# Gain rows of a third transformer layer: by memory instead of by products with broadcast columns

### What is the reference?

```python
mod = (c_act @ w_ada + b_ada)[:, None, :]
sh_m, sc_m, ga_m, sh_f, sc_f, ga_f = jnp.split(mod, 6, axis=-1)
h = _rms_norm(x, g_pre_mix) * (1.0 + sc_m) + sh_m
y = _hybrid_mixer(h, ...)
x = x + ga_m * _rms_norm(y, g_post_mix)
h = _rms_norm(x, g_pre_ffn) * (1.0 + sc_f) + sh_f
x = x + ga_f * _rms_norm(_swiglu(h, w_gate_up, w_down), g_post_ffn)
```

### What does the change do?

TensorE transposes the 16 columns at once to 16 rows on 16 partitions of one bank. ScalarE copies these to a new tile `grow`. GpSimd's queue writes the 2048 values to an internal tensor in memory and, behind the wait and the power of the key-value norm, reads them back with a stride of 0 over the partitions, so that each of the 128 gets both rows. VectorE waits for this read before the first gated residual.

```diff
@@ the plan of PSUM banks
             elif stage == "gains":
-                for v in range(2):
-                    for h in range(2):
-                        aside(("G", v, h), "act")
+                aside(("G",), "act")
@@ TensorE
             def gain_rows():
 
                 pe.wait_ge(ev("mod"), 1)
-                for v in range(2):
-                    for h in range(2):
-                        b = claim(("G", v, h))
-                        for c in range(4):
-                            k = 4 * h + c
-                            ins = mm(ps[:, b, c * P:(c + 1) * P], aff[:, 2 + v, k:k + 1].broadcast_to([P, P]), ident, start=True, stop=True)
-                        fill(ins, ("G", v, h))
+                b = claim(("G",))
+                fill(nc.tensor.transpose(ps[0:16, b, 0:P], aff[:, 2:4, :].rearrange("p v k -> p (v k)"), ident), ("G",))
@@ ScalarE
-            def gain_rows():
-
-                act.wait_ge(ev("resid", 1, 2), 4)
-                for v in range(2):
-                    for h in range(2):
-                        copy(lnb[:, v, 512 * h:512 * h + 512], ps[:, U.bank[("G", v, h)], :], ("G", v, h))
...
                     elif stage == "gains":
-                        gain_rows()
+                        copy(grow[:, :], ps[0:16, U.bank[("G",)], 0:P], ("G",))
@@ VectorE
             def add_gated(L, unit, v, t):
 
+                if unit == "y" and t == 0:
+                    dve.wait_ge(s_gain_in, 16)
@@ GpSimd
+            wait_done(gp, ("G",))
+            gp.dma_start(gain_dram.rearrange("v (k p) -> (v k) p", p=P), grow[:, :]).then_inc(s_gain_out, 16)
             power(rs[:, :, 0:1], va[:, :, 0:1], ev("var_ckv"), 1, ev("rstd_ckv"))
+            gp.wait_ge(s_gain_out, 16)
+            gp.wait_ge(ev("resid", 1, 2), 4)
+            gp.dma_start(lnb[:, :, :], bass.AP(gain_dram.tensor, gain_dram.offset, [[0, P], [D, 2], [1, D]])).then_inc(s_gain_in, 16)
```

More of the change, by code:

```diff
@@ L645, in program @@
         bias_dram = nc.dram_tensor("bias_rows", [A_H + B_H, 384], F32, kind="Internal").ap()
+        gain_dram = nc.dram_tensor("gain_rows", [2, D], F32, kind="Internal").ap()
         raw = sb("raw", [P, NRAW, SLOTW])
@@ L725, in program @@
         hb = sb("hb", [P, 2])
+        grow = sb("grow", [16, P])
         kblk = sb("kblk", [P, 32])
@@ L759, in program @@
         s_lora = sem("s_lora")
+        s_gain_out, s_gain_in = sem("s_gain_out"), sem("s_gain_in")
         s_w1 = [sem(f"s_w1_{v}") for v in range(2)]
```

### What does the profiler show before the change?

How to read it: one execution, slowest core, us unless ns; L and a number is a source line. 1 busy time by engine, 2 the same in 40 slices (tenths; PEclk the granted TensorE clock), 3 DMA queues, 4 the chain that set the end, 5 groups by cost and what they waited for, 6 DMA issues and landing times.

```text
span 1049.0 us, 14488 instructions
## 1 busy us (share of the span) xinstructions
PE 992.4 (95%) x5600; PEld 847.5 (81%) x5600; DVE 715.4 (68%) x1276; ACT 511.3 (49%) x897; POOL 47.9 (5%) x70
## 2 busy tenths in 40 slices
PE   6999989999999999998999999889988979999997
PEld 5878778888888898777888888788776768888886
DVE  3665677787886665677888787746777366666543
ACT  3455525555432346634555543345375265655531
POOL 5100020000000200011000000100000000000000
PEclk9999999999999999999999999989999989999999
DMA  8642429978694563245988776645221127666541
GB/s 290 212 140 81 121 60 301 262 221 269 212 360 137 158 191 121 82 121 162 293 242 253 257 294 229 186 148 161 82 79 42 41 68 214 186 177 198 192 171 40
DMA packets 191700, 184.97 MB, mean 176 GB/s; under 512 B 7131, under 2 KB 161014, under 8 KB 191633
## 3 DMA queue, kind: packets, MB, share of 16 engines
q1 hardware_dynamic: 188576, 175.85, 54.0%
q0 software_dynamic: 2768, 7.87, 2.5%
q10 hardware_dynamic: 288, 0.33, 0.1%
HBM read 182.97 MB, written 1.06 MB: 175 GB/s over the span
## 4 chain that ended last, share of the span: by engine, by line
PE 77%; DVE 12%; ACT 6%; issue 2%; POOL 1%; DMA 1%; SPq 0%; DVEq 0%; POOLq 0%; ACTq 0%
PE ps L1089 24%; PE ps L1041 15%; PE ps L1091 10%; DVE wl L1784 3%; PE ps L1019 3%; PE ps L1021 3%; PE ps L1020 3%; PE ps L1418 2%; ACT wh L1530 2%; PE ps L1124 2%; ACT probs L1554 2%; PE ps L1088 2%; PE ps L1177 1%; PE ps L1155 1%; PE ps L996 1%
## 5 line engine op out<-in xcount | busy, mean ns | idle before, releaser
L1089 PE MATMUL ps<-xhl,wh 128*128 128x512 f32 (+1 forms) x1040 | 359.2, 399 | 3.7 <-DVE xhl L1802 2.3
L1784 DVE TENSOR_TENSOR wl<-raw,wh 128x2048 fp32r<-128x2048 f32 (+5 forms) x140 | 303.5, 2170 | 84.2 <-ACT wh L1530 83.7
L1530 ACT ACTIVATE wh<-raw 128x2048 fp32r<-128x2048 f32 (+5 forms) x140 | 254.2, 1816 | 162.6 <-PE ps L1041 102.5
L1091 PE MATMUL ps<-xhl,wl 128*128 128x256 f32 (+1 forms) x910 | 255.2, 280 | 0.0
L1089 PEld LDWEIGHTS ps<-xhl,wh 128*128 128x128 f32 x1040 | 190.1, 191 | 38.6 <-DVE xhl L1802 2.6
L1091 PEld LDWEIGHTS ps<-xhl,wl 128*128 128x128 f32 x910 | 174.6, 192 | 5.2
L1717 ACT ACTIVATE scratch<-scratch 128x256 f32<-128x256 f32 x66 | 27.6, 418 | 144.1 <-DVE scratch L1875 144.1
L1875 DVE TENSOR_TENSOR scratch<-ps,scratch 128x256 f32<-128x256 f32 x132 | 55.7, 422 | 55.1 <-ACT scratch L1711 55.1
L1019 PE MATMUL ps<-wh,xhl 128*128 128x384 f32 (+4 forms) x204 | 74.9, 367 | 8.2 <-DVE xhl L1802 3.2
L1554 ACT ACTIVATE probs<-probs,mn 128x128 f32<-128x128 f32 (+1 forms) x128 | 56.7, 444 | 45.8 <-DVE mn L2019 45.7
L1041 PE MATMUL ps<-wh,gh 128*128 128x512 f32 x240 | 74.6, 392 | 0.0
(11 more groups left out here) (285 smaller groups left out, 1475.6 us busy)
## 6 DMA issues: line engine op xcount, KB each, us to landing
raw<-in_w_down SPq DMA_DIRECT2D x33, 1024.0 KB, 5.0
adaw<-in_w_ada SPq DMA_DIRECT2D x24, 1024.0 KB, 7.6
raw<-in_w_gate SPq DMA_DIRECT2D x44, 512.0 KB, 4.1
raw<-in_w_up SPq DMA_DIRECT2D x44, 512.0 KB, 5.5
raw<-in_w_gate_up SPq DMA_DIRECT2D x44, 512.0 KB, 5.2
raw<-in_w_in SPq DMA_DIRECT2D x12, 768.0 KB, 5.1
raw<-in_w_in SPq DMA_DIRECT2D x8, 1024.0 KB, 5.1
raw<-in_w_o SPq DMA_DIRECT2D x8, 1024.0 KB, 4.9
```

What stands on the lines that cost most here:

```text
L1089: ins = mm(o, a[:, v, k, :], xhl[:, :, k, c], start=k == 0, stop=k == KC - 1)
L1091: mm(o[:, 0, :], b[:, v, k, :], xh[:, k, c], start=False, stop=False)
L1530: me.go(activation(halves(item)[0][:, 0:n], raw[:, ITEM[item] % NRAW, 0:n], ACT.Copy), wh_ready)
L1784: me.go(V.tensor_tensor(lo[:, 0:n], raw[:, ITEM[item] % NRAW, 0:n], hi[:, 0:n].bitcast(F32), ALU.subtract), wl_ready)
```

### What were the times without the change?

| what | value |
|---|---|
| runs | 1047.11, 1052.67, 1055.21 us; median 1052.67 |
| profiled execution | 1050.87 us, span 1049.0 us |
| busy share of the span | TensorE 95%, VectorE 68%, ScalarE 49%, GpSimd 5% |
| chain of waits by engine | TensorE 77%, VectorE 12%, ScalarE 6% |
| 698 to 705 us: TensorE busy, DMA share | 7.00 of 7.00 us, 0.74 |
| 705 to 725 us: TensorE busy, DMA share | 18.58 of 20.00 us, 0.58 |
| 725 to 760 us: TensorE busy, DMA share | 33.37 of 35.00 us, 0.29 |
| longest wait of GpSimd between 690 and 760 us | 25.5 us, for VectorE's sum of squares of the key-value latents |

### What was expected?

The prediction took TensorE to bound the kernel where the change acts: 3.5 us of products removed less 0.2 us for a transpose gives 3.3 us, so 1052.7 - 3.3 = 1049.4 us, between 1045.5 and 1053.5.

### Did it help?

The edit hardly moved the run time (-0.3%).

The kernel after takes 1047.37 us as the median of 20 runs (1043.71 to 1049.85); the kernel before, timed beside it, 1050.59 us (1047.11 to 1055.26). The ratio is 0.997 with a 95% interval from 0.9957 to 0.9983: 3.2 us faster, the interval reaching from 1.8 to 4.5 us.

What follows compares the result with a forecast made beforehand.

Steps and rivals of the forecast that it cites:

- The cause: 16 products on TensorE where TensorE sets the pace: Third layer's input projection: TensorE bounds the kernel, and the chain of waits runs through the gain products, 32 records, 3.57 us.
- The terms of the sum: At the gain products in the third layer's projection: 3.5 us removed, 0.2 us for one transpose, TensorE 3.3 us earlier.
- The weights for the next blocks are converted already, two blocks ahead: Third layer's projection: weights are converted two blocks ahead when TensorE comes 3.3 us earlier; no cost counted.
- What follows hangs on TensorE and moves with it: Projection, selection, attention and feed-forward network behind the products hang on TensorE's results and should move with it, 3.3 us.
- ScalarE's four copies, 0.59 us each, are worth nothing for the end: ScalarE's copies of the gains were not on the chain; saving them gives ScalarE 2 us of room, the end nothing.
- The order of PSUM banks counts for nothing: Behind the gain products the bank order turns by one, at the same distance between users; nothing counted.
- The trip through memory is free: GpSimd's 8 KB write and 1 MB read, issued behind a wait ending near 717 us, land by about 730, needed at 835.4.
- The strongest counterargument: The 1 MB read holds the weight stream up by 5.0 us, the projection runs dry; end at about 1054.4 us.

### Why was the prediction right, and where its picture was off?

The forecast was 3.3 us less (1049.4 us, by the median then known); measured were 3.2 us less and 1047.37 us, within its range of 1045.5 to 1053.5 us. 2 us of the level come from the kernel before, whose median over 20 runs was 1050.59 us and not the 1052.67 of the first three. That the difference came out so near is in part luck: the 95% interval of the measured difference reaches from 1.8 to 4.5 us, and two errors pulled in opposite directions, as told below.

Three places of the trace are named in what follows. The gain stage is where the 16 products, or the transpose, stand in the input projection of the third layer (from 694.03 us before). The index stage is a group of ten transposes later in that projection (707.94 us). The gated residuals are the two additions that use the gains (835.4 us to 1043.7 us).

**The cause: 16 products on TensorE where TensorE sets the pace.** This held. Before, the products kept TensorE from 694.03 to 697.52 us in a projection whose products otherwise start every 0.17 us. After, the transpose stands in their place, and from the gain stage to the index stage it is 10.84 us in place of 13.91. With the products done again beside everything else that the change brought, this distance was 14.03 us and the kernel took 1050.27 us, 1.0004 of the time before; with each product done twice in the old kernel it took 1054.09 us, 1.0033 of it, and the index stage came 3.54 us later. What is taken away there comes off the end, and what is added goes on it.

**The terms of the sum, 3.5 us of products and 0.1 to 0.2 us of transpose.** Both were about right, and the sum took the wrong end of the second. From start to start the products took 3.49 us and the transpose 0.03 us (695.05 to 695.08), but the product behind either holds its place for 0.25 us in place of 0.17. That makes 3.57 us, which is also what the chain of waits gives them, and 0.11 us; with the products and the transpose both in the kernel, the stage took 3.60 us in place of 3.49, again 0.11 us for the transpose. The ten records from which the price was drawn, 1.09 us together, are ten transposes, for a transpose leaves one record here, where a float32 product leaves two: 0.11 us each. The sum counted 0.2. The transposes there have 128 columns of data and this one has 16; at 0.11 us each, the width made no difference that is seen. So 3.57 - 0.11 = 3.46 us were set free, 0.16 us more than the 3.3 of the sum.

**"The weights for the next blocks are converted already, two blocks ahead".** This step failed, in a small way. The lower part of the weights that is needed next is made while TensorE does the 12 products in front of it. In the kernel before it was done about 3.2 us before TensorE wanted it, and the old products were what gave it that time. With TensorE 3.46 us earlier, TensorE waits until 697.42 us for a part that VectorE finished at 697.4. This took back 0.35 us: 3.46 - 0.35 = 3.11, and the trace shows 13.91 - 10.84 = 3.07 us from the gain stage to the index stage. With the products back in the new kernel the wait was gone. So 0.16 us too little in the terms and 0.35 us of a wait overlooked cancel in part, which is why the sum came within 0.23 us of the trace. The trace of the kernel before held a warning: in the same projection, for the first tile of tokens, TensorE had waited 0.41 us for a lower part:

```profile
678.47 0.44 PE L1019 MATMUL ps<-wh,xhl 128*128 128x364 f32 x1 [0.41 <-DVE wl L1784]
```

**What follows hangs on TensorE and moves with it.** Held. From the index stage to the first gated residual it is 127.5 us before and 127.6 after, and over the residuals 208.3 and 208.2.

**ScalarE's four copies, 0.59 us each, are worth nothing for the end.** Held: with the products back and the copies still saved, the time was that of the kernel before (ratio 1.0004, 0.9987 to 1.0021).

**The order of PSUM banks counts for nothing.** Held: with the old order restored in the new kernel it took 1047.57 us, ratio 0.9973, and the distances between the stages were the same to 0.1 us.

**The trip through memory is free.** Held, though neither at the times nor at the prices given. GpSimd issued the read at 707.6 us, not behind 717 us: GpSimd's power for the key-value norm, which stands ahead of it, had run at 708.9 us already in the kernel before, which had been read wrongly:

```profile
708.90 0.74 POOL L2446 TENSOR_TENSOR rs<-va,half 128x2 f32<-128x2 f32 x1 [25.53 <-DVE va L2160]
```

The read landed after 8.5 us and had 117 us to spare. The 5.0 us that the forecast took for it, and for what it could take from the weights, was the median of the loads into this tile before; these are of 384 to 576 KB, and the read is of 1 MB. In three kernels that have it, the read landed after 8.5, 6.7 and 6.4 us.

The strongest counterargument was a collision with the weight stream. That happens, in a smaller measure: the 1 MB load of weights issued next behind the read lands in 7.1 to 8.2 us in the three kernels with the read and in 5.0 or 5.1 us in the two without it. It costs the end nothing: without the trip the kernel took 1046.89 us, ratio 0.9973, and 10.83 us between the gain stage and the index stage as against 10.84. TensorE never waited for these loads: no wait of TensorE for a load stands among the waits from 690 to 730 us, and ScalarE's 1.7 us wait for raw weights is there without the read too (1.8 us).

The Trainium skill's page "DMA: Bandwidth & Descriptors", in its section "Bandwidth", gives 6.15 us for 1 MB that GpSimd issues, counted without the making of the descriptors. The three reads here, 6.4 to 8.5 us from issue to landing, all lie above that. The same page's section "SWDGE vs HWDGE vs iDMA" says that the queues of the two kinds are served in turn within a DMA engine. The load of weights that lengthened behind the read, from 5.0 or 5.1 us to 7.1 to 8.2 us, agrees.

### What carries over to other kernels?

Where one engine runs without gaps and stands in the chain of waits, a side job on it can be priced by the distance between the starts around it, and that distance comes off the end; work off the chain, here four copies and a read of 1 MB, could be dropped or added for nothing, since its result is wanted late. Before writing down the full distance, look at the engines that prepare the next block: the side job may hide a conversion that then comes to light, here 0.35 of 3.46 us. To put the same value on all partitions from a few columns, one small transpose and a trip through memory suit a value that is first wanted 100 us later, and would not suit one wanted at once: from the transpose to the landing it took 21 us here (695.05 to 716.1), some 7 us of it between the landing of the write (about 700.2) and the issue of the read (707.6), which stands behind other work of GpSimd.

### What did the runs show that was not expected?

A float32 transpose of 16 columns cost TensorE 0.11 us in the stream of products, no more and no less than one of 128 columns, though its own record lasts 0.27 us. A product of a broadcast column with the identity cost 3.57/16 = 0.22 us; doing each twice made the stage longer by just these 3.57 us (7.06 in place of 3.49).

The time from the first product of the projection for the second tile of tokens to the gain stage, the same 24 products in all kernels, was 6.57 us before and 6.86, 6.36, 6.81, 6.28 and 5.85 us in the five others. In each of them TensorE starts these products at the lower of its two clock levels, 1.2 GHz (the granted clock from 687.5 to 692 us was 0.50 before), after an idle stretch of 2.1 to 2.5 us. That stretch follows another of 2.7 us, with only eight transposes between the two, which ran at a granted clock of 0.50 in three executions, 0.77 in one and 1.00 in two. TensorE changes to the upper level, 2.4 GHz (granted clock 1.00 from 693.3 us on before), with starts 0.17 us apart in place of 0.30, at a moment that differs from execution to execution by more than the 0.35 us discussed above. Whoever compares single executions at this scale has to measure from a point behind the change of level.
